# Three edits to a hybrid decoder layer: VectorE's order in the attention and at the end, one product for four, and two heads' squares on ScalarE

## The chip, the cores and the metric

The kernel runs on the 8 cores of one Trainium2 chip. Each core has TensorE (matrix products), VectorE, ScalarE, GpSimd and SyncE, which run their own queues of instructions in order and wait for each other on semaphores; SyncE's queue issues nearly all transfers. The metric is the device time in microseconds of the slowest core. The cores don't talk to each other: core c computes the 128 output rows of tokens 128c to 128c+127 and everything that they need of earlier tokens.

## What is computed

One decoder layer on x (1 x 1024 x 1024, float32): a normed projection feeds three groups of heads, each gated, and their outputs go through one more projection, a norm and the residual. Cut to what the change touches:

```python
h = rmsnorm(x, g_pre)
u = h @ w_in     # q_m k_m v_m o_m z_m i_m f_m  q_s k_s v_s z_s  q_c z_c
# mLSTM, 4 heads x 128: causal conv(4) + SiLU on q and k, running maximum m_t
dmat = b[..., :, None] - b[..., None, :] + ib[..., None, :]
m_t = maximum(inter, max(dmat, axis=-1))
s = einsum("bhtd,bhsd->bhts", q, k) * exp(dmat - m_t)
num = s @ v + inter_w * (q @ C);  den = sum(s) + inter_w * (q . n)
h = num / maximum(abs(den), exp(-m_t))
y_m = sigmoid(o_m) * head_rmsnorm(h, g_mlstm_head) * silu(z_m)
# stick-breaking attention, 4 heads x 64
beta = sigmoid(q_s k_s / 8), a[t,s] = beta[t,s] * prod_{s<j<t} (1 - beta[t,j])
y_s = head_rmsnorm(a @ v_s, g_sb_head) * silu(z_s)
# cross-attention into 256 memory tokens, 4 heads x 64
y_c = head_rmsnorm(softmax(q_c k_c) v_c, g_mem_head) * silu(z_c)
out = x + rmsnorm(concat(y_m, y_s, y_c) @ w_out, g_post)
```

## The kernel before, in words

Every core has the 1024 tokens up to its own last one (earlier cores pad with zeros in front), so its own 128 queries are always the last of eight tiles. The projections are split into a high and a low float32r part (three passes in place of a full float32 product): ScalarE rounds a weight panel of 1 MB to its high part (`high(name)`), VectorE subtracts to get the low part (`low(name)`, L1246), TensorE takes both. Panels share a few slots in SBUF; SyncE's queue asks for the next panel of a slot when TensorE is done with the last (`panel(name)` waits on `pj_done`). The order of all work is written out by hand, one list for each engine.

TensorE's list goes: key, value and memory projections; the gate sums and the maxima (L671 to L675); `values(t)`, the mLSTM values of the eight token tiles, interleaved with the attention; the key features `half_tile`; then the recurrent state and the end.

The maxima: VectorE keeps the running maximum of each head as a row, `mrow[:, 0, :]` (4 partitions x 128 tokens), and its negative in `mrow[:, 1, :]` (L1360). TensorE spreads the negative rows over all 128 partitions with four products, one for each head, of 128 columns each (L674); `sel` holds ones in row h of block h.

The attention, head by head: `sb_scores(h)` (L721) on TensorE, `sb_keep(h)` and `sb_beta(h)` (two sigmoids) on ScalarE, `sb_scan(h)` (L1423, a running product) and `sb_share(h)` (L1429) on VectorE, `sb_turn(h, part)` (four transposes, L736) on TensorE, `sb_turned(h, part)` (the copy out of PSUM, L1434) on VectorE, and for each pair of heads `sb_values(pair)` (L745), which waits for the four copies of the pair. Between them lie the steps of the own queries of the mLSTM: `own_queries(m)` on TensorE, `conv_scale`, `conv_taps` and `conv_gate` on VectorE (L1384 to L1421), `conv_first` and `conv_sigmoid` on ScalarE.

The end: `turn_keys(t)` transposes the keys of tile t, `weighted_keys(t)` on VectorE (L1535) scales them, `add_state(t)` adds them to the state. VectorE also makes the low parts of z_m1 and of two output panels (`low_out(2)`, `low("out3")`) and the product of `o_sig` with the head gains (L1583). When the state is done, VectorE forms `ns` (numerator and denominator, L1590), the denominators, the squares of the numerators (L1598), their sums for each head (L1599), then `u4` (L1601); ScalarE makes the inverse root of it (Ln, then Exp); VectorE makes the gate products (L1604, L1606) and the gated result (L1611). TensorE transposes that (L906) and runs the last products. ScalarE's list in this stretch is the sigmoid of z_m (L1199), a load of the table with Ln and Exp (L1200), then Ln and Exp:

```python
act.wait_ge(pj_done, G["z_m"] + 1)
func(sq[:, :], bank(BANK["z_m"]), ACT.Sigmoid, scale=own_rs).then_inc(z_sig, 1)
act.preload_act_table_set("natural_log_exp_and_others")
act.wait_ge(m_ms, 1)
```

Of the kernel before, what the change touches and what calls it, by code (L numbers as in the profile page):

```python
# [21 lines left out]
ALU = mybir.AluOpType  # L22
ACT = mybir.ActivationFunctionType
# [6 lines left out]
P = 128  # L30
# [8 lines left out]
H = 4  # L39
# [72 lines left out]
def hybrid_block(nc, x, x_t, gate_in, mem, mem_t, params, w_in, w_keys, w_gate, w_mem, w_out, g_head,  # L112
                 g_post, out):
    with ExitStack() as ctx:
# [13 lines left out]
        def place(reg, name, shape, dt=F32):  # L128
            n = size[dt]
            for d in shape[1:]:  # L130
                n *= d
            t = nc.alloc_sbuf_tensor_at(name, shape, dt, offset=reg["at"])
            reg["at"] += -(-n // 64) * 64
            assert reg["at"] <= reg["end"], name
            return t
# [102 lines left out]
        mrow = place(q, "mrow", [H, 2, P])  # L238
# [40 lines left out]
        def bank(b, n=HALF, off=0, parts=P):  # L279
# [41 lines left out]
            "st_done", "sd_ready", "n_done", "ns_first", "cst_ready", "inter_done"))  # L321
        m_ms, m_rs, o_ready, og_ready, z_sig, y_m = (sem(n) for n in (
# [186 lines left out]
        def _(pe):  # L509
# [163 lines left out]
            for h in range(H):  # L673
                last = pe.matmul(bank(7, P, P * h), sel[:, h, :], mrow[:, 1, :], start=True, stop=True)  # L674
            last.then_inc(ct_done, 1)  # L675
# [246 lines left out]
        def _(act):  # L922
# [192 lines left out]
            conv_sigmoid("q", 0)  # L1115
            conv_sigmoid("q", 1)
            copy_values(4)
            sb_keep(3)
            sb_beta(3)
            conv_first("q", 2)  # L1120
# [80 lines left out]

            act.wait_ge(m_ms, 1)
# [19 lines left out]
        def _(dve):  # L1222
# [137 lines left out]
            dve.tensor_scalar(mrow[:, 1, :], mrow[:, 0, :], -1.0, None, ALU.mult).then_inc(mrow_ready, 1)  # L1360
# [110 lines left out]
            conv_scale("q", 1)  # L1471
            sb_turned(1, 1)
            sb_scan(2)
            sb_share(2)
            conv_taps("q", 0)
            conv_taps("q", 1)
            conv_gate("q", 0)
            conv_gate("q", 1)
            sb_turned(2, 0)
            low("q_m1")  # L1480
            sb_turned(2, 1)
            sb_scan(3)
            sb_share(3)
            conv_scale("q", 2)
            conv_scale("q", 3)
            conv_taps("q", 2)
            conv_taps("q", 3)
            sb_turned(3, 0)
# [89 lines left out]
            weighted_keys(4)  # L1578
            weighted_keys(5)
            low("z_m1")  # L1580
            weighted_keys(6)
            dve.wait_ge(o_ready, 1)
            dve.tensor_tensor(o_sig[:, :], o_sig[:, :], g_row[:, 0:HALF], ALU.mult).then_inc(og_ready, 1)  # L1583

# [7 lines left out]
            chain(ins)  # L1592
# [5 lines left out]
            chain(dve.tensor_tensor(y3, ns[:, :, 0:DH], ns[:, :, 0:DH], ALU.mult))  # L1598
            chain(dve.tensor_reduce(ss4[:, :], y3, AX_X, ALU.add))  # L1599
# [83 lines left out]
```

## Time and profile before

| | |
|---|---|
| median of 3 runs | 247.63 us (246.64 to 248.19) |
| profiled execution | 249.01 us; span of its slowest core 246.9 us, spans of all cores 242.9 to 246.9 us |
| TensorE | busy 231.7 us (94% of the span) |
| VectorE | busy 170.3 us (69%) |
| ScalarE | busy 120.6 us (49%) |
| chain of waits | TensorE 56%, VectorE 28%, transfers 7%, ScalarE 5% of the span |
| granted TensorE clock, slowest core | 0.968 of full speed on average |

In the profile PE is TensorE, DVE is VectorE, ACT is ScalarE, SP is SyncE; times are microseconds from the start of the span, and L and a number is a line of the kernel. Matmuls are pipelined, so the printed length of a group of them runs a little into the next group. The rows below are of the slowest core.

### The profile page before, as it was taken

The numbers are of one execution on the slowest core, as the hardware profiler recorded it, in microseconds if no ns is written. First come the engines' busy times: TensorE is split into PE (matmuls) and PEld (weight loads), VectorE is DVE, ScalarE is ACT, GpSimd is POOL, SyncE is SP. The second block draws the span as 40 slices with busy tenths as digits, with TensorE's granted clock in tenths as the row PEclk, the third lists the DMA queues.
The fourth block names the chain that finished last, engine by engine and source line by source line (L and its number), as shares of the span: only waits on it lengthen the run. The fifth ranks groups of instructions, "written<-read, shape, count | busy, mean of one in ns | idle before, by whom it ended". The sixth has DMA issues, their size and how long they took to land.

```text
span 246.9 us, 3580 instructions; the slowest of 8 cores (242.9 to 246.9 us)
## 1 busy us (share of the span) xinstructions
PE 231.7 (94%) x1451; PEld 204.9 (83%) x1451; DVE 170.3 (69%) x266; ACT 120.6 (49%) x167; POOL 2.9 (1%) x19
## 2 busy tenths in 40 slices
PE   7699999999999999999997999999998999999691
PEld 6588899999998997798786897898886889999681
DVE  0565561899888844665999502959989998879713
ACT  2647571578649448443541424255446545554112
POOL 4000000000000000000000000000000000000000
PEclk9799999998899999999999999999999999999987
DMA  5999839999534431004004029944075304922002
GB/s 115 309 333 310 283 123 274 325 308 310 206 94 130 175 88 42 0 0 173 0 0 170 4 100 278 244 146 170 3 208 169 133 0 155 340 76 115 0 0 85
DMA packets 12143, 36.99 MB, mean 150 GB/s; under 512 B 1248, under 2 KB 6368, under 8 KB 9824
## 3 DMA queue, kind: packets, MB, share of 16 engines
q1 hardware_dynamic: 11696, 36.48, 46.1%
q10 hardware_dynamic: 432, 0.29, 0.5%
q8 instruction: 11, 0.18, 0.3%
q14 instruction: 4, 0.03, 0.0%
HBM read 35.20 MB, written 0.52 MB: 145 GB/s over the span
## 4 chain that ended last, share of the span: by engine, by line
PE 56%; DVE 28%; DMA 7%; ACT 5%; issue 3%; DVEq 0%; ACTq 0%
PE ps L532 34%; PE ps L592 10%; DVE k_m L1411 6%; DVE wlo L1256 5%; DMA wraw<-in_w_in 4%; PE ps L897 3%; DMA wraw<-in_w_keys 3%; DVE ht L1261 2%; DVE keep L1426 2%; ACT whi L926 2%; ACT k_m L926 2%; DVE q_m L1411 1%; DVE k_in L1397 1%; PE ps L742 1%; DVE beta L1432 1%
## 5 line engine op out<-in xcount | busy, mean ns | idle before, releaser
L532 PE MATMUL ps<-whi,ht 128*128 128x256 f32 (+1 forms) x240 | 45.1, 338 | 0.0
L1256 DVE TENSOR_TENSOR wlo<-wraw,whi 128x2048 fp32r<-128x2048 f32 x15 | 34.3, 2285 | 12.6 <-ACT whi L926 12.1
L532 PEld LDWEIGHTS ps<-whi,ht 128*128 128x128 f32 x240 | 36.3, 190 | 4.6 <-issue 0.5
L926 ACT ACTIVATE whi<-wraw 128x2048 fp32r<-128x2048 f32 (+1 forms) x23 | 31.9, 1388 | 11.9 <-DMA wraw<-in_w_in 8.4
L532 PE MATMUL ps<-ht,whi 128*128 128x512 f32 x128 | 30.7, 392 | 0.2 <-ACT whi L926 0.2
L532 PEld LDWEIGHTS ps<-ht,whi 128*128 128x128 f32 x128 | 23.7, 188 | 5.4 <-issue 0.6
L532 PE MATMUL ps<-wlo,ht 128*128 128x256 f32 (+1 forms) x120 | 23.6, 339 | 0.0
L1411 DVE SCALAR_TENSOR_TENSOR k_m<-k_in,pt,k_m 128x512 f32<-128x512 f32 x24 | 18.0, 751 | 3.4 <-ACT k_m L926 2.8
L1235 DVE SCALAR_TENSOR_TENSOR ht<-x_raw,pt,ht 128x1024 fp32r<-128x1024 f32 (+1 forms) x10 | 10.7, 1069 | 13.9 <-ACT ht L926 13.8
L592 PE MATMUL ps<-ht,whi 128*128 128x512 f32 x64 | 18.1, 421 | 2.3 <-ACT whi L926 2.3
L532 PEld LDWEIGHTS ps<-wlo,ht 128*128 128x128 f32 x120 | 18.4, 190 | 2.1 <-issue 0.2
L592 PEld LDWEIGHTS ps<-ht,whi 128*128 128x128 f32 x64 | 12.9, 205 | 5.2 <-ACT whi L926 2.4
L532 PE MATMUL ps<-vhi,ht 128*128 128x264 f32 x128 | 17.1, 286 | 0.0
L532 PEld LDWEIGHTS ps<-vhi,ht 128*128 128x128 f32 x128 | 16.3, 190 | 0.3 <-issue 0.2
L532 PE MATMUL ps<-ht,wlo 128*128 128x512 f32 x64 | 15.9, 391 | 0.0
L926 ACT ACTIVATE k_m<-k_in,pt 128x512 f32<-128x512 f32 x8 | 6.5, 814 | 17.4 <-DVE halo L1401 11.4
L926 ACT ACTIVATE ht<-x_raw,pt 128x1024 fp32r<-128x1024 f32 (+1 forms) x10 | 9.8, 978 | 9.2 <-DMA x_raw<-in_x_t 5.7
L532 PEld LDWEIGHTS ps<-ht,wlo 128*128 128x128 f32 x64 | 11.9, 188 | 2.4
L1228 DVE SCALAR_TENSOR_TENSOR nat<-nat 128x1024 f32<-128x1024 f32 x5 | 6.1, 1223 | 7.2 <-DMA nat<-in_x 7.0
L1426 DVE TENSOR_TENSOR_SCAN keep<-keep 128x1024 f32<-128x1024 f32 x4 | 9.1, 2283 | 2.2 <-ACT keep L926 2.2
L926 ACT ACTIVATE k_in<-k_m 128x512 f32<-128x512 f32 x8 | 5.1, 632 | 9.6 <-DVE k_m L1411 9.6
L532 PE MATMUL ps<-vlo,ht 128*128 128x264 f32 x64 | 9.2, 286 | 0.0
(261 smaller groups left out, 389.1 us busy)
## 6 DMA issues: line engine op xcount, KB each, us to landing
wraw<-in_w_in SPq DMA_DIRECT2D x12, 1024.0 KB, 6.2
nat<-in_x SPq DMA_DIRECT2D x4, 1024.0 KB, 9.2
x_raw<-in_x_t SPq DMA_DIRECT2D x6, 512.0 KB, 12.2
x_raw<-in_w_out SPq DMA_DIRECT2D x3, 1024.0 KB, 10.4
wraw<-in_w_mem_kv SPq DMA_DIRECT2D x2, 1024.0 KB, 13.4
braw<-in_w_in SPq DMA_DIRECT2D x2, 1024.0 KB, 6.3
x_raw<-in_x_t SPq DMA_DIRECT2D x4, 256.0 KB, 7.3
vraw<-in_w_in SPq DMA_DIRECT2D x1, 1024.0 KB, 18.0
```

The costliest lines, as they stand in the source:

```text
L532: last = pe.matmul(dst, stat(i, k), move(j, k), start=(n == 0), stop=(n == 3 * KT - 1))
L592: return pe.matmul(bank(BANK[f"k_s{half}{a}"]), wp[i][:, slot, k, P * a:P * a + P], htp[j][:, k, tok], start=(k == 0 and i == 0 and j == 0 ...
L742: last = pe.transpose(bank(6, P, P * i), beta[:, c:c + P], ident[:, :])
L897: last = pe.matmul(bank(b, HALF if n == 0 else PW), y, move, start=(first and m == 0), stop=(not first and m == len(passes) - 1))
L926: return act.activation(dst, src, f, **kwargs)
L1228: chain(dve.scalar_tensor_tensor(out=src, in0=src, scalar=1.0, in1=src, op0=ALU.mult, op1=ALU.mult, accum_out=ssx[:, t:t + 1]))
L1235: dve.scalar_tensor_tensor(out=ht[:, 1, k, t0:t1], in0=x_raw[:, k, t0:t1], scalar=pt[:, PT_GPRE + k:PT_GPRE + k + 1], in1=ht[:, 0, k, t0:t ...
L1256: dve.tensor_tensor(lo, raw, hi.bitcast(F32), ALU.subtract).then_inc(w_lo, 1)
L1261: dve.tensor_tensor(ht[:, 1, :, cs], x_raw[:, :, cs], ht[:, 0, :, cs].bitcast(F32), ALU.subtract).then_inc(out_lo, 1)
L1397: ins = dve.tensor_tensor(src[:, HALO:], bank(BANK[f"k_m{a}{half}"]), rs_bc[:, HALF * half:HALF * half + HALF], ALU.mult)
L1411: ins = dve.scalar_tensor_tensor(out=dst, in0=src[:, HALO - back:HALO - back + width], scalar=w, in1=dst, op0=ALU.mult, op1=ALU.add)
L1426: chain(dve.tensor_tensor_scan(keep[:, S - 1::-1], keep[:, S - 1::-1], keep[:, S - 1::-1], 1.0, ALU.mult, ALU.bypass))
```

## The change

- In VectorE's list in the attention, `sb_scan(2)` goes ahead of `sb_turned(1, 1)`; `low("q_m1")` goes ahead of `sb_turned(2, 0)`; the gates of the own queries 0 and 1 go behind `sb_share(3)`; `sb_turned(3, 0)` goes ahead of the taps of the queries 2 and 3. In ScalarE's list the two sigmoids of queries 0 and 1 go behind `sb_beta(3)`.
- In VectorE's list at the end, `low("z_m1")` goes ahead of `weighted_keys(5)`, and the product of `o_sig` ahead of `weighted_keys(6)`.
- The maxima: VectorE multiplies `sel` with the rows and -1 (4 partitions x 512) instead of negating the rows, and TensorE spreads all four heads with one product of 512 columns.
- VectorE squares and sums only heads 0 and 1; ScalarE squares heads 2 and 3 with an accumulated sum, behind its table load. VectorE waits for it before it multiplies the four sums.

```diff
--- before.py
+++ after.py
@@ -235,7 +235,7 @@
         gw_raw = place(again(r_gate), "gw_raw", [P, KT, GW])
         q["at"] += 2 * P * 4
         tri = place(q, "tri", [P, 2, P])
-        mrow = place(q, "mrow", [H, 2, P])
+        mrow = place(q, "mrow", [H, 1, P])
         gt = place(q, "gt", [P, NT, 2 * H])
         lf, fabs = (place(q, name, [P, NT, H]) for name in ("lf", "fabs"))
         gate_par = place(q, "gate_par", [P, NT + 2 * H])
@@ -319,6 +319,7 @@
             "ones_set", "v_ready", "kt_done", "kw_ready", "kv_done"))
         st_done, sd_ready, n_done, ns_first, cst_ready, inter_done = (sem(n) for n in (
             "st_done", "sd_ready", "n_done", "ns_first", "cst_ready", "inter_done"))
+        ns_ready, ns_squared = sem("ns_ready"), sem("ns_squared")
         m_ms, m_rs, o_ready, og_ready, z_sig, y_m = (sem(n) for n in (
             "m_ms", "m_rs", "o_ready", "og_ready", "z_sig", "y_m"))
         yt_done, yt_high, yt_low = sem("yt_done"), sem("yt_high"), sem("yt_low")
@@ -670,9 +671,8 @@
             pe.wait_ge(mrow_ready, 1)
             pe.matmul(bank(6, H), ones[0:H, :], mdiag[:, :], start=True, stop=True)
             pe.transpose(bank(6, H, H), mrow[:, 0, :], ident[0:H, 0:H])
-            for h in range(H):
-                last = pe.matmul(bank(7, P, P * h), sel[:, h, :], mrow[:, 1, :], start=True, stop=True)
-            last.then_inc(ct_done, 1)
+            pe.matmul(bank(7), ones[0:H, :], sel[:, :, :].rearrange("g h t -> g (h t)"), start=True, stop=True
+                      ).then_inc(ct_done, 1)
 
             open_group("v_m0")
             columns_of("v_m0", "v_m1", 1, 0)
@@ -1112,11 +1112,11 @@
             sb_keep(2)
             sb_beta(2)
             high("q_m1")
-            conv_sigmoid("q", 0)
-            conv_sigmoid("q", 1)
             copy_values(4)
             sb_keep(3)
             sb_beta(3)
+            conv_sigmoid("q", 0)
+            conv_sigmoid("q", 1)
             conv_first("q", 2)
             conv_first("q", 3)
             high("z_s")
@@ -1199,6 +1199,10 @@
             func(sq[:, :], bank(BANK["z_m"]), ACT.Sigmoid, scale=own_rs).then_inc(z_sig, 1)
             act.preload_act_table_set("natural_log_exp_and_others")
 
+            act.wait_ge(ns_ready, 1)
+            for h in (2, 3):
+                func(gates[:, P * h:P * h + P], ns[:, h, 0:DH], ACT.Square, accum_out=ss4[:, h:h + 1]
+                     ).then_inc(ns_squared, 1)
             act.wait_ge(m_ms, 1)
             chain(func(l4[:, :], u4[:, :], ACT.Ln, bias=epsc[:, :], scale=1.0 / DH))
             func(l4[:, :], l4[:, :], ACT.Exp, scale=-0.5).then_inc(m_rs, 1)
@@ -1357,7 +1361,9 @@
             chain(dve.tensor_tensor_scan(mrow[:, 0, :], ones[0:H, :], bank(7, P, P, H), NEG, ALU.mult, ALU.max))
             chain(dve.tensor_scalar(mrow[:, 0, :], mrow[:, 0, :], mp[:, :], None, ALU.max))
             dve.tensor_scalar(mdiag[:, :], ident[0:H, 0:H], mp[:, :], None, ALU.mult)
-            dve.tensor_scalar(mrow[:, 1, :], mrow[:, 0, :], -1.0, None, ALU.mult).then_inc(mrow_ready, 1)
+            dve.scalar_tensor_tensor(out=sel[:, :, :], in0=sel[:, :, :], scalar=-1.0,
+                                     in1=mrow[:, 0, :].unsqueeze(1).broadcast_to([H, H, P]), op0=ALU.mult, op1=ALU.mult
+                                     ).then_inc(mrow_ready, 1)
             def low_part_of_keys(h):
                 dve.wait_ge(ks_high, h + 1)
                 dve.tensor_tensor(head_part(ks_low, h)[:, h // 2, :], head_part(k_s, h)[:, h // 2, :],
@@ -1469,23 +1475,23 @@
             conv_scale("q", 0)
             sb_turned(1, 0)
             conv_scale("q", 1)
+            sb_scan(2)
             sb_turned(1, 1)
-            sb_scan(2)
             sb_share(2)
+            low("q_m1")
+            sb_turned(2, 0)
             conv_taps("q", 0)
             conv_taps("q", 1)
-            conv_gate("q", 0)
-            conv_gate("q", 1)
-            sb_turned(2, 0)
-            low("q_m1")
             sb_turned(2, 1)
             sb_scan(3)
             sb_share(3)
+            conv_gate("q", 0)
+            conv_gate("q", 1)
             conv_scale("q", 2)
             conv_scale("q", 3)
+            sb_turned(3, 0)
             conv_taps("q", 2)
             conv_taps("q", 3)
-            sb_turned(3, 0)
             sb_turned(3, 1)
             conv_gate("q", 2)
             conv_gate("q", 3)
@@ -1576,11 +1582,11 @@
             dve.tensor_tensor(sq[:, :], bank(7), dm[:, :, :].rearrange("p h t -> p (h t)"), ALU.mult
                               ).then_inc(sd_ready, 1)
             weighted_keys(4)
+            low("z_m1")
             weighted_keys(5)
-            low("z_m1")
-            weighted_keys(6)
             dve.wait_ge(o_ready, 1)
             dve.tensor_tensor(o_sig[:, :], o_sig[:, :], g_row[:, 0:HALF], ALU.mult).then_inc(og_ready, 1)
+            weighted_keys(6)
 
             low_out(2)
             low("out3")
@@ -1589,14 +1595,16 @@
             for h in range(H):
                 ins = dve.scalar_tensor_tensor(out=ns[:, h, :], in0=bank(5 + h // 2, VW, VW * (h % 2)),
                                                scalar=cols[:, OWN, h:h + 1], in1=ns[:, h, :], op0=ALU.mult, op1=ALU.add)
-            chain(ins)
+            ins.then_inc(ns_ready, 1)
+            dve.wait_ge(ns_ready, 1)
             chain(dve.scalar_tensor_tensor(out=den[:, :], in0=ns[:, :, DH], scalar=-1.0, in1=ns[:, :, DH], op0=ALU.mult,
                                            op1=ALU.max))
             chain(dve.tensor_tensor(den[:, :], den[:, :], cols[:, NT, :], ALU.max))
             chain(dve.reciprocal(r4[:, :], den[:, :]))
             y3 = gates[:, 0:HALF].rearrange("p (h e) -> p h e", h=H)
-            chain(dve.tensor_tensor(y3, ns[:, :, 0:DH], ns[:, :, 0:DH], ALU.mult))
-            chain(dve.tensor_reduce(ss4[:, :], y3, AX_X, ALU.add))
+            chain(dve.tensor_tensor(y3[:, 0:2, :], ns[:, 0:2, 0:DH], ns[:, 0:2, 0:DH], ALU.mult))
+            chain(dve.tensor_reduce(ss4[:, 0:2], y3[:, 0:2, :], AX_X, ALU.add))
+            dve.wait_ge(ns_squared, 2)
             chain(dve.tensor_tensor(ss4[:, :], ss4[:, :], r4[:, :], ALU.mult))
             dve.tensor_tensor(u4[:, :], ss4[:, :], r4[:, :], ALU.mult).then_inc(m_ms, 1)
```

## Rows read from the trace of the kernel before

**Rows 1.** The chain of waits in order of time: start, length, what

```profile
107.97 0.98 PE ps L767 x8
...
113.54 0.44 PE ps L742 x4
...
114.98 1.91 PE ps L532 x8
...
144.62 1.90 PE ps L749 x32
...
152.74 10.98 DMA wraw<-in_w_in
```

**Rows 2.** Instructions in order of time, TensorE, 100 to 140

```profile
127.11 1.12 PE L771 MATMUL ps<-ht,wlo 128*128 128x132 f32 x8 [0.51 <-DVE wlo L1256]
...
135.66 0.63 PE L742 MATMUL ps<-ident,beta 128*128 128x128 f32 x4 [1.40 <-DVE share_odd L1442]
```

**Rows 3.** Instructions in order of time, VectorE, 203 to 247

```profile
217.74 0.69 DVE L1539 TENSOR_TENSOR kw<-ps,cols 128x512 f32<-128x512 f32 x1 [1.98 <-PE ps L821]
...
221.14 0.68 DVE L1583 TENSOR_TENSOR o_sig<-o_sig,g_row 128x512 f32<-128x512 f32 x1
...
226.15 1.12 DVE L1590 SCALAR_TENSOR_TENSOR ns<-ps,cols,ns 128x129 f32<-128x129 f32 x4
...
229.36 0.16 DVE L1600 TENSOR_TENSOR ss<-ss,r 128x4 f32<-128x4 f32 x1
```

**Rows 4.** Instructions in order of time, TensorE, 66 to 88

```profile
77.18 1.13 PE L674 MATMUL ps<-mrow,sel 4*128 4x128 f32 x8
...
80.25 1.12 PE L532 MATMUL ps<-wlo,ht 128*128 128x256 f32 x8
```

**Rows 5.** Instructions in order of time, VectorE, 66 to 88

```profile
76.12 0.21 DVE L1360 TENSOR_SCALAR mrow<-mrow 4x128 f32<-4x128 f32 x1
...
77.39 2.27 DVE L1256 TENSOR_TENSOR wlo<-wraw,whi 128x2048 fp32r<-128x2048 f32 x1
```

**Rows 6.** Instructions in order of time, VectorE, 85 to 150

```profile
117.36 0.69 DVE L1442 COPY share_odd<-ps 128x512 f32<-128x512 f32 x1 [1.79 <-PE ps L742]
117.97 2.28 DVE L1426 TENSOR_TENSOR_SCAN keep<-keep 128x1024 f32<-128x1024 f32 x1
...
124.77 2.28 DVE L1256 TENSOR_TENSOR wlo<-wraw,whi 128x2048 fp32r<-128x2048 f32 x1
...
129.89 1.22 DVE L1432 TENSOR_TENSOR beta<-beta,keep 128x1023 f32<-128x1023 f32 x1
...
132.76 2.15 DVE L1411 SCALAR_TENSOR_TENSOR q_m<-q_in,pt,q_m 128x128 f32<-128x128 f32 x6
```

**Rows 7.** Instructions in order of time, ScalarE, 85 to 150

```profile
116.01 1.00 ACT L926 ACTIVATE keep<-ps 128x1024 f32<-128x1024 f32 x1
...
118.28 1.91 ACT L926 ACTIVATE whi<-wraw 128x2048 fp32r<-128x2048 f32 x1
```

**Rows 8.** Instructions in order of time, TensorE, 203 to 247

```profile
219.48 0.60 PE L821 MATMUL ps<-ident,k_m 128*128 128x128 f32 x4
...
221.28 1.16 PE L828 MATMUL ps<-vm,kw 128*128 128x129 f32 x8 [0.25 <-DVE kw L1539]
```

**Rows 9.** Instructions in order of time, ScalarE, 203 to 247

```profile
226.24 0.69 ACT L926 ACTIVATE sq<-ps,rsx 128x512 f32<-128x512 f32 x1 [3.16 <-PE ps L532]
```

**Rows 10.** Instructions in order of time, ScalarE, 85 to 206

```profile
89.51 0.47 ACT L926 ACTIVATE pc<-ps,nmx 128x256 f32<-128x256 f32 x1 [5.42 <-DVE nmx L1459]
89.88 0.20 ACT L926 ACTIVATION_READ_ACCUMULATOR pc<-ps,nmx 128x1 f32 x1
...
184.49 1.28 ACT L1153 ACT_TABLE_LOAD   x1
185.79 0.30 ACT L926 ACTIVATE l<-u,epsc 128x8 f32<-128x8 f32 x1
```

**Rows 11.** Busy time in a stretch: us, each engine, PEclk (granted clock), DMA share, GB/s

```profile
233.00:237.00 4.00, 4.00 (x19) 3.61 (x18) 0.69 (x1) 0.60 (x1) 0.00 (x0) 0.57 0.00 0
```

## The prediction, made before the changed kernel ran

> **What bounds the kernel now.** I read three views in this order. First the chain of waits: up to the end of the attention it runs almost unbroken through TensorE, at 152.74 it crosses to the transfer of panel k_m1, which takes 10.98 us, and from there on mostly VectorE carries it [rows 1]. So before 152.74 a microsecond counts if TensorE gets it, and after that if VectorE gets it. Second, TensorE's own gaps in the attention: its transposes of the last weights wait 1.40 us for a VectorE copy, and the second part of own_queries(2) waits 0.51 us for the low half of panel q_m1 [rows 2]. A third, shorter wait, for the product of head 2, lies before them. Third, the end, where VectorE itself is idle once for 1.98 us, for the transposed keys of tile 5 [rows 3].
>
> **One product in place of four.** The four products are eight passes that hold TensorE for 1.13 us [rows 4]. One product has two passes of 512 columns. No row shows such a pass on four partitions. Two of the present passes of 128 columns (0.28) are one end and all eight (1.13) the other; I take 0.5, near the lower end, since fewer weights are loaded, and TensorE would be 0.6 us earlier. VectorE pays: the negation of 4x128 took 0.21 [rows 5], the new instruction has 512 elements a partition, and one of that width took 0.68 at the end [rows 3]. So everything behind it on VectorE moves by about 0.47: the low part of head 0's keys and then the low half of v_m1, now 77.39 to 79.66 [rows 5], to 80.13. TensorE, on the path, wants that half at 80.25 now and would at 79.7; it now waits until 80.15 [rows 4]. What is left is **0.1 us**. The ends are 0.2 lost (VectorE's new instruction slower than the 512-wide row, or the product no shorter than four) and 0.2 gained.
>
> **The attention.** On VectorE scan(2) goes ahead of the copy turned(1,1). Today the copy starts at 117.36, because TensorE's transposes end then, and the scan at 117.97 [rows 6]. ScalarE's keep(2) ends at 116.01 + 1.00 = 117.01 [rows 7], so the scan can start at 117.04, and share(2) ends about 0.3 earlier. Against that, the copy is now queued behind the scan: 117.04 + 2.28 + 0.69 ends at about 120.1 where it ended at 118.05, and sb_values(0) on TensorE waits for it, to which TensorE would come at 114.98 + 1.91 + 0.44 + 1.91 = 119.2 [rows 1]. This is the added wait: about 0.9 us on the path.
>
> From there I add TensorE's steps, each at its unstalled length. sb_values is 1.90; a group of transposes with the scores behind it is 114.98 - 113.54 = 1.44; eight passes of values are 1.91; a group of transposes 0.44; two own_queries and eight passes are 113.54 - 107.97 = 5.57 [rows 1]. From 120.1: sb_values(0) to 122.0, turn(2,0) and scores(3) to 123.44, values(5) to 125.35, turn(2,1) to 125.8, own_queries and the second third of values(5) to 131.36, turn(3,0) to 131.8, the last third to 133.7. Then turn(3,1) may start, which today starts at 135.66 [rows 2].
>
> It holds if VectorE keeps ahead. Its new order, at full durations: share(2) to 121.2, low(q_m1) 2.28 to 123.4 (its high half is made on ScalarE from 118.28 to 120.19 [rows 7]), turned(2,0) to 124.1, six taps 2.15 to 126.2, turned(2,1) to 126.9, scan(3) and share(3) 3.51 to 130.3, two gates of some 0.25 each, the two conv_scale in the 1.65 between the end of share and the start of the taps today, turned(3,0) to about 133.2 [rows 6]. TensorE asks for it at 133.7. So low(q_m1) and the weights of head 3 no longer arrive late, and the cover has 0.5 us to spare; what is next late is nothing on this stretch but TensorE itself. On ScalarE the two sigmoids of q_m move behind beta(3), where VectorE asks for them some 3 us after they can be done: nothing. copy_values(4) moves up and no longer stands in front of keep(3). The smaller mrow tile costs nothing. No DMA is issued by a moved step; the panel DMAs on SP's queue follow TensorE's counts and come earlier with it. I take **1.9 us**. The ends: 2.1, since stalled transposes took 0.63 against 0.44 when not stalled [rows 1, 2]; 1.5, if two restarts that I don't foresee cost that 0.2 each.
>
> Whether this reaches the end depends on the transfer that takes over the chain at 152.74. k_m0, z_c, the head gains and k_m1 are all released by steps of TensorE behind turn(3,1), so the whole stream moves with it. I carry it over in full.
>
> **The order at the end.** low(z_m1) fills VectorE's wait of 1.98. Neighbours on VectorE overlap by 0.08 (the copy at 117.36 with its 0.69 against the scan at 117.97 [rows 6]), so it takes 2.2; weighted_keys(5) starts at 217.74 - 1.98 + 2.2 = 217.96, 0.2 late, and turn_keys(6), which ended at 219.48 + 0.60 = 220.08, ends near 220.25 [rows 3, 8]. The product of o_sig lies inside that wait. weighted_keys(6) then runs from 220.27 to 220.95, and low_out(2) follows at once, where it now follows o_sig, which ends at 221.14 + 0.68 = 221.82: VectorE is **0.87 us** ahead and the sums of ns start at 225.28 in place of 226.15 [rows 3]. add_state(6) had waited 0.25 at 221.28 [rows 8]; it gains about 0.18, and so does the z_m gate behind it.
>
> **The squares on ScalarE.** VectorE's square and reduction are halved. Two instructions of 0.68 [rows 3] can lose 2 x 0.34 at most; as part of each is there at any width, I take 0.5. But ScalarE's queue has, ahead of the two new squares, the z_m sigmoid and a table load. Its sigmoid started at 226.24, took 0.69 [rows 9], and starts 0.18 earlier now; a load takes 1.28, and the instruction behind one started 0.02 later [rows 10]. So the squares start at 226.06 + 0.69 + 0.03 + 1.28 + 0.02 = 228.08. No row shows a square of 128x128 with its accumulator read. Between 0.30 (128x8) and 0.47 (128x256) for each and 0.20 for the last read [rows 10], both are done at 228.9 to 229.2; with 0.1 for the signal I take 229.0. VectorE would have got there by itself at 229.36 - 0.87 = 228.49 without this edit. The step ss*r that is now at 229.36 [rows 3] starts at 229.0: **0.4 us** of the 0.87 is left (0.05 to 0.5). Queued behind the wait on VectorE are u, the two z products, cf and the gated result; TensorE's last transposes wait for these.
>
> A load of a table is weighed here against a rule. The trace has 1.28 us and work 0.02 us behind it [rows 10]. The Trainium skill, ScalarE: Activation LUTs, section What ACT_TABLE_LOAD costs, has 1283 ns for the load and 1380 ns for a drain with it, 2.66 us for each switch. By that the squares would start 1.4 us later and the total would be about 1.0 us faster than before, not 2.4. The trace agrees with the load and shows no drain.
>
> **Sum.** 0.1 + 1.9 + 0.4 = 2.4 us. The profiled execution took 249.0 (a span of 246.9 and 2.1 around it) and would come to 246.6. Its time lies 1.4 above the median of the runs; the terms are differences, so I take them from the median: 247.63 - 2.4 = **245.2**. The bounds together (1.35 to 2.8) give 244.8 to 246.3.
>
> **Rivals.** (a) ScalarE isn't late: if its squares end before VectorE asks for them, the end gives 0.87 + 0.5 and the total is 244.2. Against it, the load that stands ahead of them. (b) The clock: on this core the granted clock had a mean of 0.57 between 233 and 237, near the lower of its levels, 1.2 GHz, right behind TensorE's wait for the gated result [rows 11]. That wait shrinks by about 0.2. If the fall stays out, at most 4 x 0.43 = 1.7 us more are gained, and the time is 243.5. Against it, most of the wait stays. (c) The transfer is the bound, not its release: k_m1 took 10.98 us [rows 1], and if its landing is set by what all cores draw from memory and not by when it is asked for, the attention's 1.9 is hidden and 0.5 is left: 247.1. Against it, the transfers queued ahead of it are released by TensorE too. (d) Slower: VectorE's queue is blocked from the front. low(q_m1) now stands before turned(2,0), so everything of the attention hangs on panel q_m1's landing. Today its high half starts at 118.28 without waiting for a transfer [rows 7]. That start can slip by 1.0 before low(q_m1), which can't begin ahead of 121.2, is late, and by 0.5 more before TensorE is. From 119.8 on each microsecond is lost one for one; at 122.2 the 2.4 are gone, and beyond it the kernel is slower: 248.1 for a start at 122.7 (4.4 us late). Against it, ScalarE has not waited for this panel at all. (e) A switch of tables holds ScalarE longer: with one more load of 1.28 [rows 10] in front of the squares, the end loses 0.9 and the total is 246.5. The rule of the Trainium skill named above would make it so.
>
> **How the numbers follow.** Chances: forecast 0.60, (a) 0.10, (b) 0.07, (c) 0.13, (d) 0.05, (e) 0.05. A range from 244.0 to 247.1 takes in the forecast with its bounds, (a), (c) and (e), and leaves out most of (b) and (d). About 1% (2.5 us) is what a measurement of this kernel can tell from no change, and the forecast lies on it: half of it counts as faster, half as the same. With (a) and (b) faster has 0.47; with (c), (e) and most of (d) the same has 0.50; slower 0.03.
>
> **What would show it.** In the changed kernel's profile: no wait of TensorE's turn(3,1) for a VectorE copy, none of own_queries(2) for the low half of q_m1, and a new wait of about 1 us at sb_values(0); the stretch from turn(1,1) to turn(3,1) shorter by 1.9; the one product in about 0.5 us and then a short wait for v_m1's low half; VectorE idle for some 0.5 us before ss*r, released by ScalarE; the sums of ns about 0.9 earlier counted from the masked scores, the result of the gates only 0.4. The prediction is wrong if the time from the end of the attention to the masked scores grows, or if ScalarE's squares begin without the load ahead of them.

## The result and the profile after

The changed kernel takes 245.71 us (median of 21 runs, 242.86 to 247.15) against 248.23 us (246.64 to 251.26) for the kernel before on the same chips. The ratio is 0.988, 95% interval 0.9854 to 0.9907: about 3.0 us faster (2.3 to 3.6). The forecast was 2.4 us: 245.2 counted from the median of three runs of before, 245.8 counted from that of 21. This ratio and those below leave out executions in which one die ran disturbed; too few were left of the product in one pass, of the changed kernel again and of the changed kernel kept busy, so these three have no ratio and only their traces are read.

The profiled execution took 244.47 us, with a span of 242.8 us on its slowest core (7), against 246.9 us on core 3 before. TensorE is busy for 95% of the span, VectorE for 70%; of the chain of waits TensorE holds 64% and VectorE 19%, where they held 56% and 28%. The two spans differ by 4.1 us. Cut at marks that both traces have, in us (a mark is the start of the step that it names):

| from, to | before | after | change |
|---|---|---|---|
| start, turn(1,1) on TensorE | 116.72 | 116.78 | +0.06 |
| turn(1,1), turn(3,1) | 18.94 | 17.01 | -1.93 |
| turn(3,1), masked scores on VectorE | 78.81 | 78.39 | -0.42 |
| masked scores, gated result | 16.86 | 16.25 | -0.61 |
| last transposes on TensorE, last step of the result on VectorE | 10.49 | 9.21 | -1.28 |

Two lines belong to the change: the second (18.93 to 18.95 on all cores before, 16.96 to 17.01 after) and the fourth, which comes back within 0.02 on every core whose clock stays at 1.00 there. The first and the third differ more from core to core than from kernel to kernel (113.94 to 116.72 and 76.75 to 78.81 before, 113.37 to 117.15 and 76.44 to 78.39 after), so nothing is read from their +0.06 and -0.42; the third has the transfer of k_m1 in it (10.98 before [rows 1], 10.63 after). The last line goes with the granted clock, told below.

The product of the maxima. TensorE's instructions in order of time, 66 to 90, changed kernel (start, length, what; x2 is two passes), answering to [rows 4]:

```profile
77.22 1.10 PE L674 MATMUL ps<-sel,ones 4*128 4x512 f32 x2
78.25 2.17 PE L533 MATMUL ps<-whi,ht 128*128 128x256 f32 x16
80.25 1.19 PE L533 MATMUL ps<-wlo,ht 128*128 128x256 f32 x8
```

Two passes of 512 columns hold TensorE from 77.22 to 78.25, 1.03 us from start to start; the eight short ones held it for 1.06 (77.18 to 78.24). VectorE over the same stretch, answering to [rows 5]:

```profile
76.16 0.67 DVE L1364 SCALAR_TENSOR_TENSOR sel<-sel,mrow 4x512 f32<-4x512 f32 x1
...
77.89 2.27 DVE L1260 TENSOR_TENSOR wlo<-wraw,whi 128x2048 fp32r<-128x2048 f32 x1
```

The low half of v_m1 is done at 80.16, just ahead of TensorE's 80.25, which shows no wait.

The attention. The chain of waits in order of time, changed kernel, answering to [rows 1]:

```profile
113.59 0.45 PE ps L742 x4
...
117.10 2.30 DVE keep L1432
119.42 0.70 DVE share_odd L1448
120.17 1.97 PE ps L749 x32
...
150.81 10.63 DMA wraw<-in_w_in
```

The chain now runs through VectorE's scan(2) and, queued behind it, the copy turned(1,1); sb_values(0) follows at 120.17. TensorE's instructions in order of time, 112 to 137, show the price of this, a wait of 0.94 (the first line), and that nothing is left of the two waits of [rows 2] (the others).

```profile
120.17 0.32 PE L749 MATMUL ps<-share_even,v_s 128*64 128x128 f32 x1 [0.94 <-DVE share_odd L1448]
...
126.89 1.00 PE L771 MATMUL ps<-ht,wlo 128*128 128x132 f32 x8
...
133.79 0.60 PE L742 MATMUL ps<-ident,beta 128*128 128x128 f32 x4
```

VectorE makes turned(3,0) ahead of the taps, at 132.32, where the taps stood at 132.76 [rows 6]:

```profile
132.32 0.68 DVE L1448 COPY share_odd<-ps 128x512 f32<-128x512 f32 x1
```

The end. VectorE, 211 to 232, changed kernel, answering to [rows 3]:

```profile
212.18 0.68 DVE L1582 TENSOR_TENSOR sq<-ps,dm 128x512 f32<-128x512 f32 x1
...
217.95 0.69 DVE L1545 TENSOR_TENSOR kw<-ps,cols 128x512 f32<-128x512 f32 x1 [1.09 <-PE ps L821]
...
222.96 1.12 DVE L1596 SCALAR_TENSOR_TENSOR ns<-ps,cols,ns 128x129 f32<-128x129 f32 x4
...
226.46 0.16 DVE L1608 TENSOR_TENSOR ss<-ss,r 128x4 f32<-128x4 f32 x1 [0.85 <-ACT gates L926]
...
228.43 1.14 DVE L1619 SCALAR_TENSOR_TENSOR gates<-ns,cf,sq 128x128 f32<-128x128 f32 x4
```

Counted from the masked scores (the first line), weighted_keys(6) starts at +5.77, the sums of ns at +10.78, ss*r at +14.28 and the gated result at +16.25. Before, the sums started at +11.68 and ss*r at +14.89 [rows 3], and the gated result at +16.86; the two ends of that stretch, kernel before:

```profile
214.47 0.68 DVE L1576 TENSOR_TENSOR sq<-ps,dm 128x512 f32<-128x512 f32 x1
...
231.33 1.14 DVE L1611 SCALAR_TENSOR_TENSOR gates<-ns,cf,sq 128x128 f32<-128x128 f32 x4
```

The bracket of the fourth line of the changed kernel is the new wait: VectorE stands for 0.85 us for ScalarE's squares. ScalarE, same stretch, answering to [rows 9, 10]:

```profile
223.66 0.69 ACT L926 ACTIVATE sq<-ps,rsx 128x512 f32<-128x512 f32 x1 [3.16 <-PE ps L533]
224.36 1.28 ACT L1200 ACT_TABLE_LOAD   x1
225.66 0.31 ACT L926 ACTIVATE gates<-ns 128x128 f32<-128x128 f32 x1
225.87 0.19 ACT L926 ACTIVATION_READ_ACCUMULATOR gates<-ns 128x1 f32 x1
225.97 0.29 ACT L926 ACTIVATE gates<-ns 128x128 f32<-128x128 f32 x1
226.17 0.19 ACT L926 ACTIVATION_READ_ACCUMULATOR gates<-ns 128x1 f32 x1
```

The sums that the squares need were there at 224.08 (222.96 + 1.12); ScalarE takes up the load behind its sigmoid at 224.36, and the load ends at 225.64. Last, TensorE's transposes of the gated result, and the busy time of each engine in the 4 us behind them (the number after POOL's is the granted clock), answering to [rows 11]:

```profile
229.63 0.66 PE L906 MATMUL ps<-ident,gates 128*128 128x128 f32 x4 [1.84 <-DVE gates L1619]
```

```profile
230.10:234.10 4.00, 4.00 (x24) 3.40 (x23) 0.69 (x1) 0.60 (x1) 0.00 (x0) 1.00 0.00 0
```

Before, the same transposes stood so:

```profile
232.53 0.66 PE L906 MATMUL ps<-ident,gates 128*128 128x128 f32 x4 [2.15 <-DVE gates L1611]
```

TensorE's wait there is 1.84 us in place of 2.15, and the clock behind it stays at 1.00 (2.4 GHz), where it had a mean of 0.57 before [rows 11]. In this execution it fell behind that wait on 1 of 8 cores; in the profiled one of before, on 6 of 8.

### The profile page after: what moved, and what is told of

Same layout as the page of the kernel before. It is cut to its first block, busy times and chain, and to the rows that moved or that the text cites. A ratio compares the mean times of both kernels' runs of the same rounds, so it can differ in the third digit from the quotient of the medians.

```text
span 242.8 us, 3573 instructions; the slowest of 8 cores (237.4 to 242.8 us)
## 1 busy us (share of the span) xinstructions
PE 230.2 (95%) x1445; PEld 203.4 (84%) x1445; DVE 170.3 (70%) x266; ACT 120.8 (50%) x171; POOL 2.9 (1%) x19
## 4 chain that ended last, share of the span: by engine, by line
PE 64%; DVE 19%; DMA 7%; ACT 6%; issue 2%; DVEq 0%; ACTq 0%
PE ps L533 37%; PE ps L593 10%; DVE k_m L1417 7%; DMA wraw<-in_w_in 4%; PE ps L897 3%; DMA wraw<-in_w_keys 3%; DVE wlo L1260 2%; ACT whi L926 2%; ACT k_m L926 2%; PE ps L767 2%; PE ps L749 2%; DVE k_in L1403 1%; PE ps L771 1%; PE ps L742 1%; PE ps L828 1%
## 5 line engine op out<-in xcount | busy, mean ns | idle before, releaser
L533 PE MATMUL ps<-ht,wlo 128*128 128x512 f32 x64 | 15.9, 391 | 0.0
L593 PE MATMUL ps<-ht,wlo 128*128 128x512 f32 x32 | 10.1, 427 | 0.0
```

What stands on the lines that cost most here:

```text
L533: last = pe.matmul(dst, stat(i, k), move(j, k), start=(n == 0), stop=(n == 3 * KT - 1))
L593: return pe.matmul(bank(BANK[f"k_s{half}{a}"]), wp[i][:, slot, k, P * a:P * a + P], htp[j][:, k, tok], start=(k == 0 and i == 0 and j == 0 ...
```

## The experiments

The theory after the result: the gain is the attention's order, plus VectorE's order at the end less ScalarE's lateness, plus a granted clock that falls on fewer cores behind TensorE's last wait. Its rivals: the attention's gain is hidden by the transfer of k_m1; the clock changes by accident and has nothing to do with the wait; the end gains because ScalarE's squares save VectorE work.

### The attention alone

```diff
 # the kernel before, with only the two hunks of the attention
+            sb_scan(2)
             sb_turned(1, 1)
-            sb_scan(2)
             sb_share(2)
+            low("q_m1")
+            sb_turned(2, 0)
 ...
```

> Only the new order of the attention (VectorE and ScalarE), nothing at the end, four products. If the attention's gain is carried through the transfers to the end: the stretch from turn(1,1) to turn(3,1) falls from 18.9 to 17.0 us and the total by 1.9 us, ratio about 0.992; TensorE's wait for the gated result stays 2.16 us and the granted clock still falls behind it on most cores. Rival, the transfers that start at the end of the attention take the gain back and the changed kernel owes its time to the end alone: same 17.0 in the stretch, but no less total, ratio 1.000.

Ratio 0.9927 (0.9899 to 0.9955): 1.8 us faster. TensorE, 112 to 137:

```profile
115.88 0.60 PE L742 MATMUL ps<-ident,beta 128*128 128x128 f32 x4
...
132.89 0.60 PE L742 MATMUL ps<-ident,beta 128*128 128x128 f32 x4
```

From turn(1,1) to turn(3,1) it takes 16.96 to 17.01 on all cores, as in the changed kernel; the rest is as before (sums of ns at +11.68 and ss*r at +14.89 on the cores whose clock stays at 1.00 there, last wait 2.15 to 2.17), and the clock fell on 6 of 8 cores. So the attention's 1.9 us reach the end, as far as an interval of 1.1 to 2.5 us can tell. That the transfer hides them, rival (c) of the prediction, falls: by it this kernel would gain nothing.

### The copy ahead of the scan again

```diff
 # the changed kernel, VectorE's list
-            sb_scan(2)
             sb_turned(1, 1)
+            sb_scan(2)
             sb_share(2)
```

> The changed kernel, with the copy turned(1,1) ahead of scan(2) again, as it was before the change. Theory, the added wait at sb_values(0) was a loss that this one step of the change brought in: TensorE no longer waits there, VectorE's later copies still come in time, and the stretch from turn(1,1) to turn(3,1) falls from 17.0 to 16.6 us; total 0.4 less than the changed kernel, ratio to before about 0.9865. Rival, scan(2) first is what keeps the later copies in time: share(2) and all behind it come 0.3 later, turn(3,1) waits again, and the stretch is 17.0 or longer.

Ratio 0.9838 (0.9796 to 0.988); the interval meets that of the changed kernel, so the trace carries the verdict. TensorE, 112 to 137:

```profile
117.18 0.60 PE L742 MATMUL ps<-ident,beta 128*128 128x128 f32 x4
...
122.02 0.66 PE L742 MATMUL ps<-ident,beta 128*128 128x128 f32 x4 [0.49 <-DVE beta L1438]
...
133.78 0.63 PE L742 MATMUL ps<-ident,beta 128*128 128x128 f32 x4
```

The stretch takes 16.60 instead of 17.01, within 0.01 on all cores. The wait of 0.94 for the copy is gone and one of 0.49 for the later share(2) stands in its place. So this one move of the change loses 0.4 us, and the others of the attention together gain 2.3 (18.94 to 16.60); which of these gives how much was not tried singly.

### The order at the end alone

```diff
 # the kernel before, with only this hunk
             weighted_keys(4)
+            low("z_m1")
             weighted_keys(5)
-            low("z_m1")
-            weighted_keys(6)
             dve.wait_ge(o_ready, 1)
             dve.tensor_tensor(o_sig[:, :], ...).then_inc(og_ready, 1)
+            weighted_keys(6)
```

> Only the new VectorE order at the end, squares all on VectorE, attention and products as before. Theory: from the masked scores the sums of ns start at +10.8 in place of +11.7 and the gated result is 0.9 earlier, TensorE's wait for it is 1.4 to 1.5 us in place of 2.16, the granted clock stays up behind it on nearly all cores (transposes to result 9.2 us in place of 10.5 where it fell), total 0.9 plus up to 1.3 less, ratio about 0.992. Rival, the fall of the clock doesn't hang on this wait: 6 of 8 cores still show it, ratio 0.996.

Ratio 0.9935 (0.9914 to 0.9956): 1.6 us faster (1.1 to 2.1), though VectorE gives only 0.9. VectorE, 211 to 232, on core 5, whose clock stays at 1.00 there:

```profile
212.15 0.68 DVE L1576 TENSOR_TENSOR sq<-ps,dm 128x512 f32<-128x512 f32 x1
...
222.93 1.12 DVE L1590 SCALAR_TENSOR_TENSOR ns<-ps,cols,ns 128x129 f32<-128x129 f32 x4
...
226.13 0.16 DVE L1600 TENSOR_TENSOR ss<-ss,r 128x4 f32<-128x4 f32 x1
```

The sums of ns come at +10.78 and ss*r at +13.98, both 0.9 ahead of before and the latter 0.3 ahead of the changed kernel. On TensorE the last wait is 1.55 here (at most 1.56 on the others) and the clock fell on no core; this leaves 0.7 us for the clock, which is tried by itself below.

### The squares back on VectorE

```diff
 # the changed kernel
-            act.wait_ge(ns_ready, 1)
-            for h in (2, 3): func(..., ACT.Square, accum_out=...)
-            chain(dve.tensor_tensor(y3[:, 0:2, :], ...))
-            chain(dve.tensor_reduce(ss4[:, 0:2], ...))
-            dve.wait_ge(ns_squared, 2)
+            chain(dve.tensor_tensor(y3, ns[:, :, 0:DH], ns[:, :, 0:DH], ALU.mult))
+            chain(dve.tensor_reduce(ss4[:, :], y3, AX_X, ALU.add))
```

> The changed kernel, but with all four squares on VectorE. Theory, ScalarE's table load makes VectorE wait and its squares pay for less than half of what they promise: without them ss*r starts 0.3 us later than in the changed kernel if VectorE's 1.37 us for the full square and reduction is longer than ScalarE's path (+14.0 to +14.3 from the masked scores against +14.28). By the rows of after the two instructions cost 1.40 against 0.86 plus a wait of 0.85, so VectorE alone should be at +13.97: 0.3 earlier, ratio to before 0.001 below that of the changed kernel. Rival, as intended by moving the squares: it is slower than the changed kernel by 0.3 to 0.5 us.

Ratio 0.9847 (0.9804 to 0.9891). VectorE, core 5, from the masked scores on:

```profile
206.94 0.68 DVE L1577 TENSOR_TENSOR sq<-ps,dm 128x512 f32<-128x512 f32 x1
...
220.94 0.16 DVE L1601 TENSOR_TENSOR ss<-ss,r 128x4 f32<-128x4 f32 x1
```

ss*r stands at +14.00 instead of +14.28: the ScalarE edit costs 0.3 us on VectorE's path. The third rival, that it is this edit which makes the end faster, falls. The last wait is 1.55 here, at most 1.56 on the others, and the clock fell on none of the cores. The intervals of this ratio and of the changed kernel's overlap, so the trace carries this verdict.

### The squares ahead of the table load

```diff
 # the changed kernel, ScalarE's list
             func(sq[:, :], bank(BANK["z_m"]), ACT.Sigmoid, ...)
+            act.wait_ge(ns_ready, 1)
+            for h in (2, 3): func(..., ACT.Square, accum_out=...)
             act.preload_act_table_set("natural_log_exp_and_others")
-            act.wait_ge(ns_ready, 1)
-            for h in (2, 3): func(..., ACT.Square, accum_out=...)
```

> The changed kernel, with ScalarE's two squares ahead of its table load instead of behind it. If the load is what delays them: they start 1.3 us earlier, right behind the z_m sigmoid, VectorE no longer waits, ss*r is at +13.45 from the masked scores in place of +14.28, and the gated result 0.8 us earlier; TensorE waits about 1.0 us for it and the clock stays up on all cores; total 0.8 below the changed kernel, ratio to before about 0.984. Rival, the inverse root then waits for the load: cf starts no earlier and nothing is gained. By the rows the load would end about 0.5 us before its function is asked for.

Ratio 0.9841 (0.9807 to 0.9875); here too the interval meets that of the changed kernel, and the trace decides. ScalarE, then VectorE, at the end of core 5:

```profile
221.63 0.69 ACT L926 ACTIVATE sq<-ps,rsx 128x512 f32<-128x512 f32 x1 [3.16 <-PE ps L533]
222.22 0.30 ACT L926 ACTIVATE gates<-ns 128x128 f32<-128x128 f32 x1
...
222.92 1.28 ACT L1204 ACT_TABLE_LOAD   x1
224.22 0.30 ACT L926 ACTIVATE l<-u,epsc 128x4 f32<-128x4 f32 x1
```

```profile
223.61 0.16 DVE L1608 TENSOR_TENSOR ss<-ss,r 128x4 f32<-128x4 f32 x1
...
225.59 1.14 DVE L1619 SCALAR_TENSOR_TENSOR gates<-ns,cf,sq 128x128 f32<-128x128 f32 x4
```

With the masked scores at 210.16, ss*r is at +13.45 and the gated result at +15.43, 0.8 ahead of the changed kernel, and VectorE shows no wait: the whole 0.85 was the load's. The load now runs while VectorE ends its own half and goes on to u. It ends at 224.20, some 0.2 after u is there (the expectation had it 0.5 ahead), and Ln starts 0.02 behind it; the gated result loses nothing by that (1.98 from ss*r to it, 1.97 in the changed kernel), as VectorE has the z products to make meanwhile.

### The maxima as before

```diff
 # the changed kernel, with the four products and the short negation of before
-            pe.matmul(bank(7), ones[0:H, :], sel[...], start=True, stop=True).then_inc(ct_done, 1)
+            for h in range(H):
+                last = pe.matmul(bank(7, P, P * h), sel[:, h, :], mrow[:, 1, :], ...)
+            last.then_inc(ct_done, 1)
```

> The changed kernel, with the four products of 128 columns back in place of the one of 512, and VectorE's short negation. Theory, such a product costs by its columns and not by its passes, so the one product took TensorE 1.03 us as the four did: no difference, ratio to before 0.988 as the changed kernel. Rival, the longer VectorE instruction costs something further on: 0.1 to 0.5 us faster than the changed kernel.

Ratio 0.9862 (0.9829 to 0.9896), not to be told from the changed kernel's. TensorE, 66 to 90:

```profile
76.91 1.13 PE L675 MATMUL ps<-mrow,sel 4*128 4x128 f32 x8
77.97 2.17 PE L533 MATMUL ps<-whi,ht 128*128 128x256 f32 x16
```

1.06 us from start to start, against 1.03 for the one product; from there to the product with v_m1's low half it is 3.06 to 3.08 us here and 3.03 to 3.05 in the changed kernel, over all cores. This part of the change is worth 0.03 us in the traces, and nothing that the times can show.

### The product in one pass

```diff
 # the changed kernel; sel and the ones are rounded, the low part of the maxima is left out
-            pe.matmul(bank(7), ones[0:H, :], sel[...], start=True, stop=True).then_inc(ct_done, 1)
+            pe.matmul(bank(7), ones_r[0:H, :], sel[...], start=True, stop=True).then_inc(ct_done, 1)
```

> The changed kernel, with the one product made in float32r, one pass, so the maxima are spread in their high part only (the low part is left out). Theory of the prediction's cover: were the product short (0.25 to 0.3 us in place of 1.03), TensorE would come to v_m1's low half 0.75 us earlier, but VectorE makes that half no earlier, so TensorE waits there and is only about 0.1 us ahead behind it. Rival: VectorE's part is early enough and the full 0.75 us are carried on to the first transposes of the attention.

TensorE, 66 to 90:

```profile
73.59 0.48 PE L674 MATMUL ps<-sel,ones_r 4*128 4x512 f32 x1
74.00 2.16 PE L533 MATMUL ps<-whi,ht 128*128 128x256 f32 x16
...
76.59 1.22 PE L533 MATMUL ps<-wlo,ht 128*128 128x256 f32 x8 [0.43 <-DVE wlo L1260]
```

One pass holds TensorE for 0.41, so it is 0.6 earlier, the gain that the prediction gave to the change; and then it waits 0.43 for v_m1's low half. From the product's start to that half's product it is 3.00 here and 3.04 on the same core of the changed kernel (77.58 to 80.62). So the cover that the prediction named, VectorE's longer instruction, would have eaten nearly all of the gain had there been one: 0.04 us come through. The rival, that the gain is carried on, falls.

### TensorE kept busy ahead of the last wait

```diff
 # the kernel before, TensorE's list
+                    for _ in range(6):
+                        pe.matmul(bank(4, P), ident[:, :], ident[:, :], start=True, stop=True)
                     pe.wait_ge(y_m, 1)
```

> The kernel before, with six products of the identity added on TensorE while it waits for the gated result; nothing else. Theory, the granted clock falls behind the long wait: with TensorE at work through most of it the transposes-to-result stretch is 9.2 us on all cores in place of 10.5 on six of eight, and the total falls by about 1.0 to 1.3 us, ratio 0.995 to 0.996. Rival, the clock falls there for another reason (the load of all cores): 10.5 stays on most cores, ratio 1.000.

Ratio 0.9964 (0.9935 to 0.9994): 0.9 us faster (0.1 to 1.6) with more work. TensorE at the end, and the stretch behind its transposes:

```profile
229.54 1.50 PE L905 MATMUL ps<-ident 128*128 128x128 f32 x12
231.85 0.66 PE L908 MATMUL ps<-ident,gates 128*128 128x128 f32 x4 [0.81 <-DVE gates L1613]
```

```profile
232.30:236.30 4.00, 4.00 (x24) 3.41 (x23) 0.69 (x1) 0.60 (x1) 0.00 (x0) 1.00 0.00 0
```

The wait shrinks from 2.16 to 0.81, the clock behind it stays at 1.00 on all 8 cores, and the last step of the result starts 9.19 to 9.21 behind the transposes on each. The stretch of the attention (18.93 to 18.95) and the gated result (+16.86 to +16.87 on the cores whose clock stays at 1.00 ahead of it) are as before. So the fall hangs on what TensorE did before it, and it cost 1.28 us on a core (10.49 against 9.21) and 0.9 on the kernel's time. The second rival, that the clock changes by accident, falls.

### The changed kernel again, and kept busy

```diff
 # the changed kernel as it is; and with this
+                    for _ in range(5):
+                        pe.matmul(bank(4, P), ident[:, :], ident[:, :], start=True, stop=True)
                     pe.wait_ge(y_m, 1)
```

> The changed kernel itself, unchanged, a second look. Where the wait for the gated result was 1.84 us the granted clock fell behind it on 1 of 8 cores in the changed kernel, and on 5 of 8 in each of two experiments with the same 1.84. If the fall at this length of wait is a matter of chance, another 2 to 6 cores show it; if the changed kernel is different, 0 or 1. Ratio to before 0.985 to 0.990.

> The changed kernel with five products of the identity on TensorE while it waits for the gated result. If the fall of the clock there is what still costs the changed kernel something: transposes to result 9.2 us on all 8 cores, ratio to before 0.002 to 0.004 below that of the changed kernel in the same call. Rival: the slowest core is decided elsewhere and the ratio is the same.

Unchanged, the wait was 1.84 on 5 cores, and the clock fell on 3 of these; kept busy, it was at most 0.72, and the clock fell on none of 8. With all profiled executions together:

| TensorE's wait for the gated result | cores on which the clock fell behind it |
|---|---|
| 2.15 to 2.17 (before, attention alone) | 12 of 16 |
| 1.83 to 1.85 (changed kernel twice, copy first, four products, product in one pass) | 1 of 8, 3 of 5, 5 of 8, 5 of 8, 4 of 6 |
| 1.73 and 1.75 (one core each of the product in one pass and the changed kernel again) | none of 2 |
| up to 1.63 (all others) | none |

At 1.84 the fall comes on 18 of 35 cores and no row tells which. That the profiled execution of the changed kernel has it on one core only is luck. What the fall still costs the changed kernel in time, the question of the second expectation, stays open, as neither run has a ratio.

### The best of both

```diff
 # the changed kernel: the two moves told above together
             func(sq[:, :], bank(BANK["z_m"]), ACT.Sigmoid, ...)
+            (the squares of heads 2 and 3)
             act.preload_act_table_set("natural_log_exp_and_others")
 ...
+            sb_turned(1, 1)
             sb_scan(2)
-            sb_turned(1, 1)
```

> The changed kernel with both repairs: ScalarE's squares ahead of its table load, and turned(1,1) ahead of scan(2). If the two are independent, the stretch in the attention is 16.6 us and the gated result starts at +15.44 from the masked scores, as in each alone: 0.8 + 0.4 = 1.2 us below the changed kernel, ratio to before about 0.983. Rival, something else is next late and one of the two gains nothing beside the other.

Ratio 0.9797 (0.9759 to 0.9836), 243.43 us: 5.0 us faster than before, and faster than the changed kernel, whose interval (0.9854 to 0.9907) lies above. VectorE, end:

```profile
212.42 0.68 DVE L1582 TENSOR_TENSOR sq<-ps,dm 128x512 f32<-128x512 f32 x1
...
225.88 0.16 DVE L1608 TENSOR_TENSOR ss<-ss,r 128x4 f32<-128x4 f32 x1
```

The stretch of the attention takes 16.60, ss*r stands at +13.46, the last wait is 1.02 to 1.03 and no core's clock fell behind it.

The terms add up within the intervals, which are too wide to check each by itself. With 1.9 for the attention (2.3 with the copy first), the end's gain up to ss*r from each trace, and 0.9 where no core's clock falls, the sums stand against the measured differences so:

| kernel | sum, us | measured, us |
|---|---|---|
| attention alone | 1.9 | 1.8 (1.1 to 2.5) |
| order at the end alone | 0.9 + 0.9 = 1.8 | 1.6 (1.1 to 2.1) |
| squares on VectorE | 1.9 + 0.9 + 0.9 = 3.7 | 3.8 (2.7 to 4.9) |
| squares first | 1.9 + 1.4 + 0.9 = 4.2 | 3.9 (3.1 to 4.8) |
| copy ahead of the scan | 2.3 + 0.6 + (0 to 0.9) = 2.9 to 3.8 | 4.0 (3.0 to 5.1) |
| maxima as before | 1.9 + 0.6 + (0 to 0.9) = 2.5 to 3.4 | 3.4 (2.6 to 4.3) |
| changed kernel | 1.9 + 0.6 + (0 to 0.9) = 2.5 to 3.4 | 3.0 (2.3 to 3.6) |
| best of both | 2.3 + 1.4 + 0.9 = 4.6 | 5.0 (4.1 to 6.0) |

## Why the prediction was right, and where it was not

**The attention** (1.9) measured 1.93, and step by step: scan(2) at 117.10 for 117.04, the copy's end at 120.11 for 120.1, the added wait 0.94 for 0.9, turn(3,1) at 133.79 for 133.7, on a core that stands 0.06 later at turn(1,1). Both waits of [rows 2] are gone, and none came beside the added one that it had foreseen: low(q_m1) and turned(3,0) have the lead that it gave them. ScalarE did not wait for panel q_m1, so rival (d) did not come. What it didn't draw from its own sum is that the added wait could be had off again by leaving the copy in front.

**The product** (0.1) failed at the step "I take 0.5, near the lower end, since fewer weights are loaded". It measured 1.03, near the upper end of 1.13: in these rows a pass of 512 columns takes about what four of 128 take, 0.51 against 4 x 0.13, so that fewer loads of weights saved 0.03 at most. The end "two of the present passes (0.28)" took a pass's price as fixed whatever its width. VectorE's new instruction was sized right (0.67 for 0.68), and its cover too (v_m1's low half is done at 80.16 for 80.13). That a step missed by 0.5 moved the sum by 0.1 only is owed to this cover; the short wait behind the product, one of the signs, did not come.

**The order at the end** (0.87) measured 0.90, with weighted_keys(6) at +5.77 where the prediction had 220.27, which is +5.80 from the masked scores at 214.47.

**The squares** were seen rightly as late, behind the table load, with VectorE waiting; the size was off. The squares with their reads take 0.70 where 0.8 to 1.1 stood, since each read overlaps the next square (225.87 and 225.97), and they start at +13.48 for +13.61, as the sigmoid ahead of the load comes 0.29 earlier (+11.48 for +11.77), not 0.18. So 0.6 of the 0.9 is left, not 0.4. VectorE's wait, 0.85, was named as some 0.5; the prediction's own terms give 1.0, as VectorE with half the squares would be ready at 228.49 - 0.5 = 228.0 and goes on at 229.0. Work starts 0.02 behind a load of 1.28, here and with the squares first, so rival (e) falls. The Trainium skill, ScalarE: Activation LUTs, section What ACT_TABLE_LOAD costs, puts a drain of 1380 ns beside the load; these traces show none. Rival (a) fails for the reason given against it: with the load in front, ScalarE is late.

**The clock**, rival (b), was held too small. Its reason, "most of the wait stays", took it that a wait of nearly the old length ends in the same fall. The wait shrank by 0.32, not 0.2, and with 1.84 in place of 2.16 the clock falls on 1 to 5 of 8 cores, where 12 of 16 fell. Its price was held too large: 1.7 us at most, where the traces have 1.28 on a core and the kernel's time 0.9. That is up to 0.9 us on the total which the sum of 2.4 lacks; with the real terms, 1.9 + 0.6 and some part of the 0.9, it is 2.5 to 3.4 against 3.0 measured. So the total came out near for the right main reason, the attention, and in part by luck: the product was 0.1 too much, the squares 0.2 too little, and the clock was left out. How much of the clock's 0.9 is in the median of 21 runs is not settled, as only a few executions were profiled.

## What to carry to other kernels

When an engine is given work that another has no time for, look at what stands in front of it in the new queue: here a table load of 1.28 us turned a saving of 0.5 into a loss of 0.3, and moving the work ahead of it, where the table at hand could do it, gave 0.8 back. Weigh a matmul by its columns and passes, not by how many instructions issue it: 1.03 us for one product of 512 columns, 1.06 for four of 128. A wait of TensorE shortly ahead of its last busy stretch is worth more than its length if the granted clock falls behind it: filling it with products that nobody reads gave 0.9 us (0.1 to 1.6) without moving anything else.

## What the runs showed of the hardware beyond that

The clock has a third reading in these runs, 0.81. In the execution of the kernel before, cores 4 to 7 show it ahead of the end for some 5 us, cores 0 to 3 do not. The busy time of each engine on core 4, and what VectorE shows there:

```profile
205.00:209.00 4.00, 4.00 (x37) 4.00 (x36) 3.26 (x4) 2.70 (x3) 0.00 (x0) 1.00 1.10 342
...
210.00:214.00 4.00, 4.00 (x32) 4.00 (x31) 1.08 (x3) 3.22 (x3) 0.00 (x0) 0.81 0.28 109
```

```profile
213.84 0.69 DVE L1539 TENSOR_TENSOR kw<-ps,cols 128x512 f32<-128x512 f32 x1 [2.92 <-PE ps L821]
```

VectorE's wait for the transposed keys is 2.92 there instead of 1.98, and the sums of ns come at +12.62 instead of +11.68. Over all runs such spells at the end move the sums by 0.2 to 1.6 us, on cores that differ from execution to execution. What sets them off was not tried. Neither TensorE's load nor the DMA share tells by itself: the share was 1.10 on core 4 and 0.85 on core 5 between 205 and 209, ahead of their spells, and core 3, with TensorE busy throughout and a share of 1.00 between 210 and 214, kept its clock.
